# More channel-mixer steps ahead of a chunk's first attention score, in a transformer layer on eight cores

**Profile.** The page is one execution under the profiler, slowest core; times in us unless marked ns, Lnnn a source line. Parts: engine busy times, 40 slices in busy tenths (PEclk is TensorE's granted clock), DMA queues, the critical chain, the costliest instruction groups (busy, mean ns, idle before and its releaser), DMA issues.

```text
span 4407.0 us, 81413 instructions; the slowest of 8 cores (4388.4 to 4407.0 us)
## 1 busy us (share of the span) xinstructions
PE 4039.1 (92%) x27080; PEld 1959.5 (44%) x27080; DVE 2136.1 (48%) x3939; ACT 1634.0 (37%) x2116; POOL 1115.4 (25%) x1102
## 2 busy tenths in 40 slices
PE   3758989999999999989999998999999999998988
PEld 1324444444444444445444444444444444444544
DVE  2343454544545355453646446364454536445354
ACT  1324144363323425246232424526332342534620
POOL 4343132211313222131222213222132322213110
PEclk7779999999999999999999999999999999999999
DMA  9888753735556274552746455273464637455243
GB/s 187 181 184 173 229 172 97 222 108 168 183 165 196 91 231 128 166 171 82 222 135 218 151 175 172 82 229 118 158 190 151 210 99 220 131 165 174 87 159 116
DMA packets 390049, 715.54 MB, mean 162 GB/s; under 512 B 42000, under 2 KB 95376, under 8 KB 389648
## 3 DMA queue, kind: packets, MB, share of 16 engines
q1 hardware_dynamic: 299808, 559.68, 40.2%
q0 software_dynamic: 37856, 56.00, 8.0%
q10 hardware_dynamic: 51984, 94.66, 6.5%
HBM read 662.36 MB, written 97.26 MB: 172 GB/s over the span
## 4 chain that ended last, share of the span: by engine, by line
PE 72%; DVE 8%; SPq 6%; DMA 6%; issue 4%; POOL 2%; ACT 1%; DVEq 0%; ACTq 0%; POOLq 0%
PE bpair L804 25%; PE bpair L815 14%; PE bpair L605 11%; PE bpair L641 8%; PE bpair L656 6%; PE bpair L769 5%; SPq L1299 4%; PE bpair L783 4%; DMA Qa<-qd 3%; SPq L1319 2%; DVE H L948 1%; DVE lnst L936 1%; DMA wbf<-w 1%; DVE H L1112 1%; DMA w<-wall 1%
## 5 line engine op out<-in xcount | busy, mean ns | idle before, releaser
L873 ACT ACTIVATE pt<-bpair 128x1024 bf16<-128x1024 f32 x1012 | 1034.0, 1024 | 1056.1 <-PE bpair L641 1052.5
L804 PE MATMUL bpair<-hT,w 128*128 128x512 bf16 x5632 | 1377.5, 386 | 1.2 <-ACT hT L892 1.2
L605 PE MATMUL bpair<-xT,w 128*128 128x512 bf16 x3712 | 838.4, 381 | 39.9 <-DMA w<-wall 24.6
L804 PEld LDWEIGHTS bpair<-hT,w 128*128 128x128 bf16 x5632 | 517.5, 99 | 657.1 <-issue 130.6
L1213 POOL TENSOR_SCALAR_AFFINE_SELECT pt<-pt 128x1024 bf16<-128x1024 bf16 x364 | 397.1, 1093 | 1241.7 <-ACT pt L873 1241.5
L815 PE MATMUL bpair<-w,act 128*128 128x512 bf16 x2816 | 653.4, 380 | 3.0 <-DMA w<-wall 3.0
L1123 DVE SCALAR_TENSOR_TENSOR tm<-sg,bpair 128x512 f32<-128x512 f32 x352 | 241.9, 687 | 714.5 <-ACT sg L899 713.1
L605 PEld LDWEIGHTS bpair<-xT,w 128*128 128x128 bf16 x3712 | 360.9, 98 | 493.7 <-issue 71.6
L656 PEld LDWEIGHTS bpair<-V,pt 128*128 128x128 bf16 x7584 | 358.5, 99 | 275.1 <-issue 69.0
L880 ACT ACTIVATE sg<-bpair 128x512 f32<-128x512 f32 x256 | 152.8, 597 | 745.6 <-PE bpair L605 745.6
L656 PE MATMUL bpair<-V,pt 128*128 128x65 bf16 x7584 | 390.7, 195 | 41.0 <-POOL pt L1213 28.4
(11 more groups left out here) (110 smaller groups left out, 3254.5 us busy)
## 6 DMA issues: line engine op xcount, KB each, us to landing
w<-wbf SPq DMA_DIRECT2D x1582, 256.0 KB, 4.5
w<-wbf ACTq DMA_DIRECT2D x238, 256.0 KB, 5.0
H<-x SPq DMA_DIRECT2D x64, 512.0 KB, 5.8
out<-H SPq DMA_DIRECT2D x64, 512.0 KB, 4.1
w<-wall POOLq DMA_DIRECT2D x123, 256.0 KB, 11.0
wbf<-w ACTq DMA_DIRECT2D x123, 256.0 KB, 7.2
qd<-ro SPq DMA_DIRECT2D x160, 128.0 KB
xT<-xt POOLq DMA_DIRECT2D x16, 1024.0 KB, 12.6
```

The source lines that it names most:

```text
L605: mm = t.matmul(k.bank[b], w[:, j * 128:(j + 1) * 128], k.xT[:, j, :], start=j == 0, stop=j == 7)
L804: mm = t.matmul(k.bank[b], w[:, j * 128:(j + 1) * 128], k.hT[:, j, :], start=j == 0, stop=j == 7)
L873: a.activation(out=k.pt[u % 4][:], in_=k.pair[e % 2][:], func=AF.Exp, scale=0.125).then_inc(*s["exp"].tick(u))
```

**Old kernel.**

| what | before |
|---|---|
| time, median of 3 runs | 4405.15 us (4403.16 to 4406.62) |
| profiled execution | 4408.04 us |
| its span, slowest core | 4407.0 us (all cores 4388.4 to 4407.0) |
| TensorE matmuls busy | 4039.1 us, 92% |
| VectorE busy | 2136.1 us, 48% |
| ScalarE busy | 1634.0 us, 37% |
| GpSimd busy | 1115.4 us, 25% |
| HBM | 172 GB/s over the span |
| mean granted TensorE clock | 0.960 |

**Task.**

```python
def token_mixer(u, w_in, sinks, ...):
    z = u @ w_in
    ...
    qa = rope(heads_q(qa, A_KV_HEADS, A_REP), pos)
    ka = rope(heads_kv(ka, A_KV_HEADS), pos)
    oa = banded_attention(qa, ka, heads_kv(va, A_KV_HEADS), A_WINDOW, sinks.reshape(A_KV_HEADS, A_REP))
    ...
    kcmp = compress(heads_kv(kc, B_KV_HEADS), cmp_pe_k, cmp_w1_k, cmp_b1_k, cmp_w2_k)
    vcmp = compress(heads_kv(vc, B_KV_HEADS), cmp_pe_v, cmp_w1_v, cmp_b1_v, cmp_w2_v)
    o_cmp, p_cmp = compressed_attention(qn, kcmp, vcmp)
    idx = select_blocks(p_cmp)
    o_slc = selected_attention(qn_rot, rope(heads_kv(ksl, B_KV_HEADS), pos), heads_kv(vsl, B_KV_HEADS), idx)
    o_win = banded_attention(qn_rot, rope(heads_kv(kw, B_KV_HEADS), pos), heads_kv(vw, B_KV_HEADS), B_WINDOW, None)
    ...
    y = gm[:, :, 0] * (oa @ w_proj_a) + gm[:, :, 1] * (ob @ w_proj_b)
    return y @ w_out

def reference(x, w_in, ...):
    for l in range(DEPTH):
        m = token_mixer(x, ...)
        h = layer_norm(ALPHA * x + m, ln1_g[l], ln1_b[l])
        f = (jax.nn.silu(h @ w_gate[l]) * (h @ w_up[l])) @ w_down[l]
        x = layer_norm(ALPHA * h + f, ln2_g[l], ln2_b[l])
    return x
```

**Patch.** The number of channel-mixer steps ahead of the first score goes from 8 to 20. The first four gate/up pairs use the bank pairs 6, 4, 2 and 0 in turn (before: 6, 4, 6, 6). The last unit of a query tile of mixer A counts double in the shares by which the rest of the steps is spread, and the first compressed unit `c` stands behind two bands of mixer A in place of three.

```diff
@@ branch_units
-    out = band("a", q0, 1) + band("a", q0 + 1, 1) + band("a", q0 + 2, 1) + [("c", q0, 0, True, True)] + band("a", q0 + 3, 1)
+    out = band("a", q0, 1) + band("a", q0 + 1, 1) + [("c", q0, 0, True, True)] + band("a", q0 + 2, 1) + band("a", q0 + 3, 1)
@@ channel_steps
-        b = 2 * (hc % 4) if alone else (4 if hc == 1 else 6)
+        b = 2 * (hc % 4) if alone else 6 - 2 * hc if hc < 4 else 6
@@ Plan.attention
-            heavy[x + 3] = 2 if kind == "c" and qt >= 8 else 1
+            heavy[x + 3] = 2 if kind == "a" or kind == "c" and qt >= 8 else 1
@@ Plan.attention
-        fi = min(len(fill), 8)
+        first = 20
+        fi = min(len(fill), first)
         self.steps += fill[:fi]
         m = max(0, len(fill) - keep - fi)
@@ Plan.attention
-            while fill and fi < 8 + share * m // total:
+            while fill and fi < first + share * m // total:
                 self.steps.append(fill[fi])
                 fi += 1
```

**Predicted.** The prediction took TensorE to bound the kernel, so only its gaps could change: 9.4 us filled less 7.2 us of new idling is 2.2 us a chunk, times 15 is 33 us, giving 4372 us (4325 to 4402 us).

**Outcome.** The kernel needs nearly the same time, 0.45% more.

| what | before | after |
|---|---|---|
| time, median | 4406.0 us (5 runs) | 4430.93 us (5 runs, lowest 4420.39) |
| ratio of the comparable runs | 1 | 1.0045, 95% interval 1.0032 to 1.0059 |
| profiled execution | 4408.04 us | 4420.39 us |
| its span, slowest core (all cores) | 4407.0 us (4388.4 to 4407.0) | 4419.3 us (4393.0 to 4419.3) |
| TensorE matmuls busy | 4039.1 us | 4076.8 us |

So the change made the kernel about 0.45% slower on this chip, where 33 us less had been forecast.

A forecast was written before the change was run, and what follows sets the result against it.

The forecast's parts named there:

- the gap would mostly move: Around a chunk's first score: TensorE's 9.4 us wait ahead of it is filled, but 7.2 us of idling comes behind it.
- The gap behind the score: After the first or second score: TensorE idles some 7.2 us for the eleventh gate/up block, expected to land at 2452.8 us.
- The forecast gain of 2.2 us a chunk: Per chunk: 9.4 us of idle time filled less 7.2 us of new idling, times 15 is 33 us.
- Leaving the clock's cost as it was: Half clock after TensorE's idle gap: the new gap is long enough for it to fall again, so its cost stays unchanged.
- TensorE hardly waits later in attention: Attention after the gap: the reason given for pricing mixer A's double weight and the earlier compressed unit at nothing.
- its way to slower: Eleventh block 3 us later than the median and ScalarE's exponentials showing in attention: 4420 us; slower was given 0.08.
- The double weight and the earlier compressed unit: nothing: In attention: mixer A's double weight and the compressed unit's earlier place were priced at nothing.

**Why the prediction was wrong.**

The prediction said 4372 us (4325 to 4402 us), faster by 33 us; the slowest core took 4420.4 us and more, 0.32 to 0.59% over the kernel before. That the gap would mostly move was right. The step that failed is the one by which the rest of attention costs nothing: it cost 1.7 us a chunk, more than the 1.5 us that the moved gap left over. So a chunk won 9.2 us ahead of its first score and paid 9.4 us, 7.7 us of them in a new wait for a weight block behind it.

**The main cause.** Twelve more channel-mixer steps fill TensorE's wait for the rotated queries (9.9 us of idle time ahead of the score before, 0.7 us after), but twenty steps use up all ten gate/up blocks that are in the ring. The eleventh is issued by SyncE behind the last query read, and TensorE stands still for it right behind the first score: 7.7 us a chunk, with the granted clock at 0.50 (1.2 GHz) around it as before. With the eight loads issued ahead of the last query reads, and nothing else changed, that wait fell from 111.2 to 26.0 us in total and the kernel took 4306.69 to 4323.23 us, 2.05% less than before the change (interval 1.57 to 2.53%). The same loads moved in the kernel before won nothing (ratio 1.0022, interval 0.9951 to 1.0092; the 13 chunks from the third on took 17.6 us more). So the wait, and not the work, had moved. The Trainium skill's page "DMA: Bandwidth & Descriptors" (Anatomy of one DMA — SWDGE (gpsimd) path) says that a semaphore wait happens on the issuing sequencer before dispatch. The trace agrees: on SyncE's queue the two last query reads, the second of which waits until 2440.8 us for a write, take 6.98 us, and the weight load behind them, whose buffer had been free since the compression matmuls, starts only then.

**The gap behind the score.** TensorE's idle time for the eleventh block was forecast at 7.2 us and measured at 7.1, 7.2, 8.1 and 8.3 us in the four kinds of chunk, 7.7 us on average. This step was right in kind and 0.5 us short. The forecast gain of 2.2 us a chunk thus was 9.2 - 7.7 = 1.5 us by these two terms. Leaving the clock's cost as it was fitted nearly too: the time at half clock past the first 550 us fell only from 186 to 171 us a core.

**"TensorE hardly waits later in attention": the step that failed.** The prediction priced the rest of attention at nothing. In the changed kernel the small gaps there (all of TensorE's idle time in attention but the long one at the first score) were 4.6 us a chunk in place of 3.55, and the busy time 0.65 us longer. Twelve steps more in front are twelve fewer between the units, 94 in place of 106, and TensorE then comes to a value bank before VectorE has drained it, that is copied its last contents out. With the steps spread that thinly in the kernel before, and eight still in front, the small gaps grew from 3.55 to 5.2 us a chunk (the waits for VectorE in them from 2.8 to 4.4 us), the busy time by 1.0 us, and the four cores without a disturbed clock took 1% more. With the twenty steps and their banks alone the small gaps were 5.5 us, the busy time was 1.15 us longer and the kernel was 0.81% slower (interval 0.46 to 1.16%): that part loses, where it had been forecast to win. The longer busy time is in part the clock's: matmuls ran at half clock for 5.5 us a chunk before, 6.3 us with the thin spread and 6.7 us with the twenty steps, which by estimate (at full clock they would take half as long) accounts for 0.4 of the 1.0 us and 0.6 of the 1.15 us. The rest is not settled.

In the whole change the waits for VectorE came out as before, 2.7 us a chunk for 2.8, since its two other parts took them back (they were 4.0 us without these). New there are waits of TensorE for ScalarE's exponentials: 1.25 us a chunk, where there had been none (on core 3, scores waited for them 12.8 us in 20 times, 1.7 us in 4 before). The prediction had these only in its way to slower, which it put at 4420 us together with an eleventh block that lands 3 us late. That the measured time is near this figure is luck: the exponentials did show, but the block was only 0.5 us later than forecast.

**"The double weight and the earlier compressed unit: nothing".** Also wrong, in the other direction. The double weight of mixer A's last unit in the spread of the steps and the compressed unit one band earlier, put alone into the kernel before, made the kernel 0.44% faster (interval 0.28 to 0.59%). TensorE's waits of 13.1 us for the mask rows of the selected branch disappeared, and those for mixer A's drain fell from 20.3 to 11.7 us: more steps now lie at the drains, and the compressed unit's long chain starts one band earlier. Which of the two does how much was not tried. Waits of up to 1.8 and 3.0 us for these tiles stood in the trace of the kernel before; they were small beside the 9.4 us and were read as no room, whereas all waits for VectorE in attention came to 2.8 us a chunk, more than the whole gain of 2.2 us that was forecast.

**The sum.** A chunk pays 7.7 us behind the score, 1.05 us in small gaps and 0.65 us busy, and wins 9.2 us: +0.2 us, and the 13 chunks from the third on took 3432.7 us in place of 3429.8. The forecast had -2.2 us. Of the 2.4 us between the two, 0.7 us lie in the two terms of the gap and 1.7 us in what had been set to nothing.

**What is left of the 0.45%.** The slowest core was 12.3 us longer in the first profile, but the mean of the eight only 3.4 us in the first two chunks and 2.9 us in the next 13. The slowest core came to the third chunk at 551.3 us (546.1 before), and it had a granted clock of 0.81 for 180 us there. It was no single execution: the same core was the slowest in all three comparable ones, at 4419.3 to 4429.9 us. On another chip the unchanged change showed no such clock, reached the third chunk at 535.1 us and was 0.14% slower (0 to 0.28%). So some 0.1% belongs to the plan's steady chunks (2.9 and 4.5 us in 13 chunks on the mean core), and the rest did not come again on the other chip. Why cores sat at 0.81 is open; it had begun before the first score of the program.

**The range.** It ended below the kernel before, at 4402 us, on a net gain of 33 us out of terms of 9.4 and 7.2 us a chunk. One microsecond of error in either of them is 15 us, and the neglected terms were of that size.

**What to carry to other kernels.**

When a wait is filled with later work, follow that work's own supply: count the buffers that are already loaded, find the load of the first one that is not, and read in which queue and behind which waiting transfer it is issued. Here the changed kernel was 2% faster than before only together with the earlier loads; the filling without them, or the loads without the filling, paid nothing. And work taken from a place was filling something there as well: price the small gaps of the stage it leaves, 1.6 us a chunk here with nothing else changed, and not just the large gap that it fills.

**What the runs showed of the hardware.**

In a stretch of the changed kernel, 380 to 440 us on core 7, the mean granted clock was 0.78, against 0.96 on that core before (PEclk is the third number from the end):

```profile
380.00:440.00 60.00, 55.37 (x370) 24.70 (x368) 21.79 (x40) 27.79 (x31) 22.73 (x29) 0.78 0.71 147
```

In the kernel before, the same stretch of that core:

```profile
380.00:440.00 60.00, 58.98 (x435) 28.32 (x434) 21.71 (x37) 29.52 (x32) 21.36 (x27) 0.96 0.83 186
```

Apart from 0.50 and 1.00 the record holds a level of 0.81 there. It came on cores 0, 1, 6 and 7 in the first trace of the change, for 54 to 197 us each, all of it in the first 460 us, and on four cores of the kernel with thin shares, on two of them in the last stretch of the run. Four other kernels had it for 2 to 9 us on up to four cores; the kernel before and the repeat of the change did not have it at all. From 172 to 204 us of the first trace of the change the four cores at 0.81 have 122 or 123 matmuls each, the four others at 0.98 to 1.00 have 146 to 150. The Trainium skill's page "TensorE: Matmul & The Clock Gate" (Part 1: The HAM clock gate) names 13/16, 81.2%, as a third state beside the two of 1.2 and 2.4 GHz, and says that it takes a whole die. The traces agree on the level (0.812); that it takes the whole die they do not bear out, as in that stretch two cores of each die had it and two did not.

A group of eight weight loads of 256 KB issued while small query reads are under way delays those reads: a chunk's last read of the queries landed 9.35 us after its issue in place of 8.0 us, and the idle time ahead of the score in the kernel before grew by 1.4 us a chunk.
